# Four blocks of the output projection moved in between the last tiles of the gate merge, and the barrier between the two stages removed

## The chip, the cores and the metric

The kernel runs on the eight cores of one Trainium2 chip. Each core computes one of the eight sequences of the batch, and the cores exchange nothing. The metric is the device time of the slowest core, in microseconds (us).

## The reference

The reference is one decoder block over x of 8 x 2048 x 1024 in float32. An attention branch and a convolution branch are computed from one input projection, and then merged, projected and normalised:

```python
y_attn = o @ w_attn_proj[l]
y_conv = u @ w_conv_proj[l] + b_conv_proj[l]
gate_attn, gate_conv = jnp.split(gates, 2, axis=-1)
merged = jax.nn.sigmoid(gate_attn) * y_attn + jax.nn.sigmoid(gate_conv) * y_conv
out = merged @ w_out[l]
h = layer_norm(DEEPNORM_ALPHA * h + out, post_ln_g[l], post_ln_b[l])
```

Only these lines concern the change. Here `o` and `u` are the finished outputs of the two branches, and `layer_norm` takes mean and variance over the 1024 channels of each token.

## The kernel before

The program is written as a list of operations. `Sched.add` (line 52) appends an operation to the list of its engine and derives its waits from the tiles that it reads and writes and from the PSUM banks that it uses. Each engine then runs its own list strictly in the order in which the Python code appended to it. Transfers that are appended to "pool" are issued by the POOL engine in the same list as POOL's arithmetic. An operation on PE consists of a whole group of matmuls, and all of its waits stand ahead of the first matmul of the group. `soft_barrier` (line 94) makes every later operation of the other engines (not PE) wait for the last operations of all engines and for the last transfers.

The last two stages are the ones that the change touches.

The **gate merge** (lines 870 to 905) runs over m, eight blocks of 128 channels, and inside over t, four tiles of 512 tokens. In this text (m,t) is one such tile. For each tile PE runs one operation `mmC` of 24 matmuls (lines 884 to 890) into four of the eight PSUM banks, alternately banks 0 to 3 and banks 4 to 7. ACT takes two sigmoids (lines 894 and 896), DVE two products (lines 898 and 900), and POOL adds them into `mergedT[:, m, tok]` (line 903). In the names of the profile, `ps` are banks 0 to 3 and `pd` are banks 4 to 7. PE goes from tile to tile without waiting for POOL, since nothing in the stage reads `mergedT`.

The **output projection with its LayerNorm** (lines 907 to 995) runs over 16 blocks n of 128 tokens. It is written as seven steps g0 to g6 per block. `pipeline` (line 198) appends them in slanted order: in pipeline step k it appends g6 of block k-6, then g5 of block k-5, and so on down to g0 of block k.

- g0 loads the next block's rows of x into one of three buffers `xres` (line 921, issued by POOL), runs 16 matmuls of the block into two banks (line 937; PE reads `mergedT` of all eight m at tile t = n // 4), and has DVE form ALPHA times x plus the product, half a block at a time (line 941, called "residual sum" in this text).
- g1 squares the block on ACT and sums it (line 951); g2 is three small DVE operations (lines 957, 962, 964); g3 is a square root on ACT (line 970); g4 is two small DVE operations (lines 975, 976); g5 normalises on ACT (line 982).
- g6 multiplies and adds the two LayerNorm parameters on DVE (lines 989 and 991) and stores the block from SP (line 993).

A load of block n+1 may only start when the residual sum that last used its buffer is done, three blocks earlier. `xres` and the seven `hres` buffers lie over the buffers of the gate merge, and the soft barrier of line 907 keeps them apart.

Of the kernel before, what the change touches and what calls it, by code (L numbers as in the profile page):

```python
# [278 lines left out]
def build(T=SEQ, D=D_MODEL):  # L279
    KC = D // 128  # L280
    NTB = T // 128
    NTT = T // 512
# [34 lines left out]
    def B(i):  # L317
        return ("ps", i)
# [541 lines left out]
    markC2 = A.p  # L860
# [9 lines left out]
    it = 0  # L870
    for m in range(KC):
        wi = wg_next
        if m + 1 < KC:
            wg_next = load_wg(m + 1)
        for t in range(NTT):
            bk = [(it % 2) * 4 + i for i in range(4)]
            sl = it % 2
            it += 1
            tok = slice(t * 512, (t + 1) * 512)

            def mmC(e, wi=wi, m=m, tok=tok, bk=bk):
                ins = None
                for c in range(KC):
                    ins = e.matmul(ps[bk[0]][:, :], wbuf[wi][:, c, 0:128], xT[:, c, tok], start=(c == 0), stop=(c == KC - 1))  # L884
                for c in range(KC):
                    ins = e.matmul(ps[bk[1]][:, :], wbuf[wi][:, c, 128:256], xT[:, c, tok], start=(c == 0), stop=(c == KC - 1))  # L886
                for c in range(4):
                    ins = e.matmul(ps[bk[2]][:, :], wap[:, c, m * 128:(m + 1) * 128], oaT[:, c, tok], start=(c == 0), stop=(c == 3))
                for c in range(4):
                    ins = e.matmul(ps[bk[3]][:, :], wcp[:, c, m * 128:(m + 1) * 128], ucT[:, c, tok], start=(c == 0), stop=(c == 3))  # L890
                return ins
            S.add("pe", mmC, reads=[("w", wi), "wap", "wcp"] + [("oaT", c, t) for c in range(4)] + [("ucT", c, t) for c in range(4)],
                  banks=[B(b) for b in bk])
            S.add("act", lambda e, sl=sl, bk=bk: e.activation(out=sg1[sl][:, :], in_=ps[bk[0]][:, :], func=AF.Sigmoid),  # L894
                  writes=[("sg1", sl)], banks=[B(bk[0])])
            S.add("act", lambda e, sl=sl, bk=bk: e.activation(out=sg2[sl][:, :], in_=ps[bk[1]][:, :], func=AF.Sigmoid),
                  writes=[("sg2", sl)], banks=[B(bk[1])])
            S.add("dve", lambda e, sl=sl, bk=bk: e.tensor_tensor(out=m1[sl][:, :], in0=ps[bk[2]][:, :], in1=sg1[sl][:, :], op=ALU.mult),  # L898
                  reads=[("sg1", sl)], writes=[("m1", sl)], banks=[B(bk[2])])
            S.add("dve", lambda e, sl=sl, bk=bk, m=m: e.scalar_tensor_tensor(out=m2[sl][:, :], in0=ps[bk[3]][:, :], scalar=bcp[:, m:m + 1],  # L900
                                                                             in1=sg2[sl][:, :], op0=ALU.add, op1=ALU.mult),
                  reads=[("sg2", sl), "bcp"], writes=[("m2", sl)], banks=[B(bk[3])])
            S.add("pool", lambda e, sl=sl, m=m, tok=tok: e.tensor_tensor(out=mergedT[:, m, tok], in0=m1[sl][:, :], in1=m2[sl][:, :],  # L903
                                                                        op=ALU.add),
                  reads=[("m1", sl), ("m2", sl)], writes=[("mg", m, t)])

    S.soft_barrier()
    A.p = markC2
    NSL = 7
    NXR = 3  # L910
    xres = [A.alloc("xres", [128, D], F32) for _ in range(NXR)]
    hres = [A.alloc("hres", [128, D], F32) for _ in range(NSL)]
    junk = [A.alloc("junk", [128, D], BF16) for _ in range(2)]
    bst = [A.alloc("bst", [128, 4], F32) for _ in range(NSL)]
    mv = [A.alloc("mv", [128, 2], F32) for _ in range(NSL)]
    nmr = [A.alloc("nmr", [128, 2], F32) for _ in range(NSL)]
    assert A.p <= endB - 2 * 4 * D * 2, (A.p, endB)
# [5 lines left out]
    def g0(n):  # L923
        sl = n % NSL
        t = n // 4
        xs = n % NXR
        if n == 0:
            load_xres(0)
        if n + 1 < NTB:
            load_xres(n + 1)  # L930
        for hf in range(NH2):
            bank = (n * NH2 + hf) % 8

            def mo(e, hf=hf, bank=bank):
# [6 lines left out]
            S.add("dve", lambda e, hf=hf, bank=bank: e.scalar_tensor_tensor(  # L941
                out=hres[sl][:, hf * 512:(hf + 1) * 512], in0=xres[xs][:, hf * 512:(hf + 1) * 512], scalar=ALPHA, in1=ps[bank][:, :],
                op0=ALU.mult, op1=ALU.add, accum_out=bst[sl][:, hf:hf + 1]),
                reads=[("xres", xs)], writes=[("hres", sl, hf), ("bst", sl, hf)], banks=[B(bank)])

    def hk_(sl):
        return [("hres", sl, hf) for hf in range(NH2)]

    def g1(n):
        sl = n % NSL  # L950
        S.add("act", lambda e: e.activation(out=junk[n % 2][:, :], in_=hres[sl][:, :], func=AF.Square, accum_out=bst[sl][:, 2:3]),
              reads=hk_(sl), writes=[("junk", n % 2), ("bst", sl, 2)])

    def g2(n):
        sl = n % NSL
# [60 lines left out]
```

How the kernel before makes its waits and increments, by code:

```python
                def body(eng):  # L168
                    waited = {}
                    for op in self.q[ename]:
                        need = {}
                        for p in op.deps:
                            if need.get(p.sem_key, 0) < p.sig_val:
                                need[p.sem_key] = p.sig_val
                        if op.dma and op.prev_ring is not None:
                            p = op.prev_ring
                            if need.get(p.sem_key, 0) < p.sig_val:
                                need[p.sem_key] = p.sig_val
                        for k, v in need.items():
                            if waited.get(k, 0) < v:
                                eng.wait_ge(sems[k], v)
                                waited[k] = v
                        ins = op.fn(eng)
                        if op.dma:
                            ins.then_inc(sems[op.sem_key], 16)
                        elif op.signal:
                            ins.then_inc(sems[op.sem_key], 1)
```

## Time and profile before

| | |
|---|---|
| Time of the runs shown | 905.77 us, median of 2 (900.61 and 910.92) |
| Profiled execution: its own time | 839.75 us |
| Profiled execution: span of the slowest core | 838.2 us (core 3) |
| PE busy in the span | 728.1 us, 87% |
| DVE busy in the span | 306.8 us, 37% |
| ACT busy in the span | 352.5 us, 42% |
| POOL busy in the span | 130.8 us, 16% |

The profiled execution is a single one, and 66 us shorter than the median of the runs. All rows below are of it. A row of the timeline begins with the start and the duration in us. What stands in brackets at its end is how long the engine sat idle before it, and what ended that. Shares are averages over stages with different limits, so the stage in question is read by itself.

### The profile page before, as it was taken

To read this page: it belongs to the slowest core of one execution; us is meant where nothing else is said; L and a number is where in the kernel's file an instruction comes from. 1 tells how busy PE (TensorE), PEld (TensorE's weight loads), DVE (VectorE), ACT (ScalarE), POOL (GpSimd) and SP (SyncE) were. 2 spreads that over 40 slices of the span, in tenths; PEclk is the share of its full clock that TensorE was granted. 3 is DMA by queue.
4 is the path that set the end of the run, shared out by engine and by line. 5 is a ranking of instruction groups with operands and counts; after the bars stand their busy time and mean duration, and the time that the engine had idled before them with its cause. 6 is when DMAs were issued, how large, how long until landed. Compare 5 with 4: busy or idle time off the path is not lost.

```text
span 838.2 us, 12950 instructions; the slowest of 8 cores (833.4 to 838.2 us)
## 1 busy us (share of the span) xinstructions
PE 728.1 (87%) x4409; PEld 358.0 (43%) x4409; DVE 306.8 (37%) x855; ACT 352.5 (42%) x553; POOL 130.8 (16%) x185
## 2 busy tenths in 40 slices
PE   0689979989999999999898899979599999999920
PEld 0344334446565656544343344434244444444400
DVE  1112211004645466413711315154122222217887
ACT  0122111378888888839012334354122222216453
POOL 3110000001313223210010000002323333321100
PEclk9989989999999999999899999999899999999975
DMA  7961340330000000003072000004622222106753
GB/s 126 140 93 22 71 79 1 51 51 2 2 2 2 3 2 1 2 1 51 1 106 21 1 1 0 1 0 61 84 20 25 26 26 26 13 26 205 230 189 156
DMA packets 39341, 40.22 MB, mean 48 GB/s; under 512 B 22859, under 2 KB 30828, under 8 KB 39276
## 3 DMA queue, kind: packets, MB, share of 16 engines
q0 software_dynamic: 33856, 28.32, 21.7%
q1 hardware_dynamic: 5420, 11.07, 3.9%
q8 instruction: 36, 0.59, 0.3%
q14 instruction: 29, 0.24, 0.1%
HBM read 50.13 MB, written 9.18 MB: 71 GB/s over the span
## 4 chain that ended last, share of the span: by engine, by line
PE 69%; DVE 10%; DMA 9%; issue 6%; ACT 3%; POOL 1%; DVEq 0%; SPq 0%; ACTq 0%; POOLq 0%
PE pd L451 14%; PE ps L786 13%; PE ps L617 6%; PE pd L465 6%; DMA xbst<-x 4%; PE pd L587 4%; PE ps L884 3%; PE pd L886 3%; PE ps L886 3%; PE pd L884 3%; DMA wbuf<-w_in 2%; PE ps L624 2%; DVE hres L989 2%; PE pd L595 2%; DMA gscr<-grep 1%
## 5 line engine op out<-in xcount | busy, mean ns | idle before, releaser
L451 PE MATMUL pd<-xT,wbuf 128*128 128x512 bf16 x640 | 145.0, 388 | 11.8 <-ACT xT L403 5.0
L604 ACT ACTIVATE pT<-pd 128x1024 bf16<-128x1024 f32 (+3 forms) x160 | 138.2, 905 | 23.7 <-PE pd L595 15.6
L786 PE MATMUL ps<-upad,diag 128*128 128x512 bf16 x496 | 111.8, 388 | 4.0 <-DVE diag L737 4.0
L451 PEld LDWEIGHTS pd<-xT,wbuf 128*128 128x128 bf16 x640 | 63.1, 100 | 92.0 <-issue 21.7
L617 PE MATMUL ps<-vaug,pT 128*128 128x130 bf16 x1088 | 89.3, 222 | 0.0
L786 PEld LDWEIGHTS ps<-upad,diag 128*128 128x128 bf16 x496 | 49.0, 99 | 66.3 <-issue 9.9
L617 PEld LDWEIGHTS ps<-vaug,pT 128*128 128x128 bf16 x1088 | 66.6, 98 | 19.1 <-issue 16.8
L587 PE MATMUL pd<-qT,kT 64*128 64x512 bf16 (+3 forms) x320 | 57.7, 356 | 6.6 <-ACT pT L604 5.9
L465 PE MATMUL pd<-wbuf,xT 128*128 128x512 bf16 x256 | 57.5, 388 | 5.6 <-DVE vaug L404 5.6
L903 POOL TENSOR_TENSOR mergedT<-m,m 128x512 bf16<-128x512 f32 x32 | 40.5, 1269 | 77.8 <-DVE m L900 77.8
L794 ACT CAST ybf<-ycf 128x512 bf16<-128x512 f32 x16 | 9.8, 615 | 89.2 <-DVE ycf L791 60.4
L465 PEld LDWEIGHTS pd<-wbuf,xT 128*128 128x128 bf16 x256 | 25.3, 100 | 37.8 <-issue 9.1
L791 DVE TENSOR_SCALAR ycf<-ps,convb 128x512 f32<-128x512 f32 x16 | 12.0, 750 | 76.6 <-PE ps L786 73.4
L894 ACT ACTIVATE sg<-ps 128x512 f32<-128x512 f32 x16 | 9.6, 597 | 72.1 <-PE ps L890 72.1
L884 PE MATMUL ps<-xT,wbuf 128*128 128x512 bf16 x128 | 31.6, 392 | 8.9 <-DMA wbuf<-w_in 8.9
L898 DVE TENSOR_TENSOR m<-ps,sg 128x512 f32<-128x512 f32 x16 | 11.1, 692 | 74.9 <-ACT sg L894 57.7
L669 POOL TENSOR_TENSOR rstd<-rstd,mhalf 128x4 f32<-128x4 f32 x16 | 16.1, 1008 | 131.9 <-DVE rstd L666 131.9
L484 PE MATMUL ps<-ident,xbst 128*128 128x128 bf16 x128 | 12.6, 262 | 27.2 <-DMA xbst<-x 25.9
L894 ACT ACTIVATE sg<-pd 128x512 f32<-128x512 f32 x16 | 9.6, 597 | 63.3 <-PE pd L890 63.3
L898 DVE TENSOR_TENSOR m<-pd,sg 128x512 f32<-128x512 f32 x16 | 11.1, 691 | 54.7 <-ACT sg L894 35.9
L886 PE MATMUL ps<-xT,wbuf 128*128 128x512 bf16 x128 | 30.2, 379 | 0.0
L886 PE MATMUL pd<-xT,wbuf 128*128 128x512 bf16 x128 | 30.2, 379 | 0.0
(126 smaller groups left out, 948.3 us busy)
## 6 DMA issues: line engine op xcount, KB each, us to landing
xres<-x POOLq DMA_DIRECT2D x16, 512.0 KB, 4.6
y<-hres SPq DMA_DIRECT2D x16, 512.0 KB, 3.2
wbuf<-w_in POOLq DMA_DIRECT2D x6, 1024.0 KB, 10.3
wbuf<-w_in POOLq DMA_DIRECT2D x20, 256.0 KB, 4.6
xbst<-x POOLq DMA_DIRECT2D x16, 256.0 KB, 11.0
wout<-w_out POOLq DMA_DIRECT2D x8, 256.0 KB, 9.7
wap<-w_attn_proj POOLq DMA_DIRECT2D x1, 1024.0 KB, 11.7
wcp<-w_conv_proj POOLq DMA_DIRECT2D x1, 1024.0 KB, 16.4
```

What stands on the lines that cost most here:

```text
L451: ins = e.matmul(ps[bank][:, :], wbuf[wi][:, c, mi * 128:(mi + 1) * 128], xT[:, c, t * 512:(t + 1) * 512], start=(c == 0), stop=(c == KC - 1))
L465: ins = e.matmul(ps[bank][:, :], xT[:, c, n * 128:(n + 1) * 128], wbuf[wi][:, c, :], start=(c == 0), stop=(c == KC - 1))
L587: ins = e.matmul(ps[sb[c]][:, 0:ncol], kT[pr, h, j * 128:(j + 1) * 128], qT[pr, h, t * 512 + c0:(t + 1) * 512], start=True, stop=True)
L595: ins = e.matmul(ps[sb[c]][:, off:off + 128], ident[:, :], BT8[:, h, dist, :], start=False, stop=True, skip_group_check=True)
L604: S.add("act", lambda e: e.activation(out=pT2[pi][:, :, 0:ncol], in_=pdv[:, :, 0:ncol], func=AF.Exp, scale=SCALE), writes=[("pT", 0, pi), ...
L617: ins = e.matmul(ps[bank][:, col:col + 130], pT2[pts[c]][:, c, rr * 128 - c0:(rr + 1) * 128 - c0], vaug[:, j, h, :], start=(j == 0 and fir ...
L786: ins = e.matmul(ps[bank][:, :], diag[:, cc, j, :], upad[:, cc, t * 512 + j:t * 512 + j + 512], start=(j == 0), stop=(j == CONV_K - 1))
L884: ins = e.matmul(ps[bk[0]][:, :], wbuf[wi][:, c, 0:128], xT[:, c, tok], start=(c == 0), stop=(c == KC - 1))
L886: ins = e.matmul(ps[bk[1]][:, :], wbuf[wi][:, c, 128:256], xT[:, c, tok], start=(c == 0), stop=(c == KC - 1))
L894: S.add("act", lambda e, sl=sl, bk=bk: e.activation(out=sg1[sl][:, :], in_=ps[bk[0]][:, :], func=AF.Sigmoid), writes=[("sg1", sl)], banks= ...
L898: S.add("dve", lambda e, sl=sl, bk=bk: e.tensor_tensor(out=m1[sl][:, :], in0=ps[bk[2]][:, :], in1=sg1[sl][:, :], op=ALU.mult), reads=[("sg ...
L903: S.add("pool", lambda e, sl=sl, m=m, tok=tok: e.tensor_tensor(out=mergedT[:, m, tok], in0=m1[sl][:, :], in1=m2[sl][:, :], op=ALU.add), re ...
```

## The change

The code of g0 to g6 is moved ahead of the gate merge and is unchanged but for the lines below. The steps of the pipeline become a list `fsteps` of 22 functions. The first four of them (steps 0 to 3) are called inside the gate merge, right after tile (7,0) has been appended, the other 18 after the gate merge. The soft barrier is gone. As the tiles of the gate merge are still in use, most new tiles get memory of their own: there are two `xres` buffers in place of three, one `junk` in place of two, and two of the seven `hres` buffers still lie over tiles of the gate merge and wait for these (`after=sgm_keys`).

```diff
+    NSL = 7
+    NXR = 2
+    hres = [A.alloc("hres", [128, D], F32) for _ in range(5)]
+    hres += [A.alloc_at("hres", [128, D], F32, markC2 + k * 4 * D) for k in range(2)]
+    xres = [A.alloc("xres", [128, D], F32) for _ in range(NXR)]
+    junk = [A.alloc("junk", [128, D], BF16) for _ in range(1)] * 2
...
+    sgm_keys = [(k, i) for k in ("sg1", "sg2", "m1", "m2") for i in range(2)]
...
+                reads=[("xres", xs)], writes=[("hres", sl, hf), ("bst", sl, hf)], banks=[B(bank)],
+                after=sgm_keys if sl >= 5 else ())
...
+    def fstep(step):
+        def run():
+            for si in reversed(range(len(fstages))):
+                i = step - si
+                if 0 <= i < NTB:
+                    fstages[si](i)
+        return run
+    fsteps = [fstep(k) for k in range(NTB + len(fstages) - 1)]
...
-    S.soft_barrier()
-    A.p = markC2
-    NSL = 7
-    NXR = 3
...
+            if m == KC - 1 and t == 0:
+                for st_ in fsteps[:4]:
+                    st_()
+
+    for st_ in fsteps[4:]:
+        st_()
```

Three places show the order. PE comes first, at the last four tiles of the gate merge, which in the kernel before run on to the end of the program like this (x32 are two blocks, four PSUM banks):

```order
 L888 MATMUL pd<-oaT_46,wap_123 128x512 x4
 L890 MATMUL pd<-ucT_47,wcp_124 128x512 x4
 L937 MATMUL ps<-wout_126,mergedT_125 128x512 x32
 L937 MATMUL pd<-wout_126,mergedT_125 128x512 x32
 L937 MATMUL ps<-wout_126,mergedT_125 128x512 x32
```

In the changed kernel PE has this around tile (7,0), whose last row is the first one here:

```order
 L990 MATMUL ps<-ucT_47,wcp_124 128x512 x4
 L900 MATMUL ps<-wout_126,mergedT_125 128x512 x32
 L900 MATMUL pd<-wout_126,mergedT_125 128x512 x32
 L984 MATMUL pd<-xT_43,wbuf_44 128x512 x8
 L986 MATMUL pd<-xT_43,wbuf_44 128x512 x8
 L988 MATMUL pd<-oaT_46,wap_123 128x512 x4
 L990 MATMUL pd<-ucT_47,wcp_124 128x512 x4
```

Blocks 0 to 3 now stand between the tiles (7,0) and (7,1), and three tiles with 72 matmuls have come behind them. Tile (7,1) uses the banks `pd`, which blocks 2 and 3 fill just ahead of it.

The second place is POOL at the end of the gate merge. Before, the loads of x all stand behind the last addition:

```order
 L903 TENSOR_TENSOR mergedT_125<-m_89_131,m_91_133 128x512
 L903 TENSOR_TENSOR mergedT_125<-m_90_132,m_92_134 128x512
 L921 DMA xres_135<-x 128x1024
 L921 DMA xres_136<-x 128x1024
 L921 DMA xres_137<-x 128x1024
```

In the changed kernel it reads as follows, from the addition of tile (7,0) on:

```order
 L1003 TENSOR_TENSOR mergedT_125<-m_89_131,m_91_133 128x512
 L884 DMA xres_142<-x 128x1024
 L884 DMA xres_143<-x 128x1024
 L884 DMA xres_142<-x 128x1024
 L884 DMA xres_143<-x 128x1024
 L884 DMA xres_142<-x 128x1024
 L1003 TENSOR_TENSOR mergedT_125<-m_90_132,m_92_134 128x512
 L1003 TENSOR_TENSOR mergedT_125<-m_89_131,m_91_133 128x512
 L1003 TENSOR_TENSOR mergedT_125<-m_90_132,m_92_134 128x512
 L884 DMA xres_143<-x 128x1024
```

The loads of blocks 0 to 4 stand ahead of the additions of (7,1) to (7,3), and the load of block 5 is the first one behind them.

The third place is DVE. In the changed kernel it runs these rows from the products of tile (7,0) on (`bst`, `mv` and `nmr` are the small statistics):

```order
 L1000 SCALAR_TENSOR_TENSOR m_91_133<-ps,bcp_64,sg_87_129 128x512
 L904 SCALAR_TENSOR_TENSOR hres_135,bst_145<-xres_142,ps 128x512 x2
 L904 SCALAR_TENSOR_TENSOR hres_136,bst_146<-xres_143,ps 128x512 x2
...
 L904 SCALAR_TENSOR_TENSOR hres_137,bst_147<-xres_142,pd 128x512 x2
...
 L904 SCALAR_TENSOR_TENSOR hres_138,bst_148<-xres_143,pd 128x512 x2
 L998 TENSOR_TENSOR m_90_132<-pd,sg_86_128 128x512
```

The four residual sums and six small operations have come ahead of the products of the tiles (7,1) to (7,3). All multiplications and additions of g6 stay behind the gate merge.

## Rows read from the trace of the kernel before

**Rows 1.** Spans and clock of cores and dies (us, mean granted clock).
```profile
core 3: 838.2 us, clock 0.957
die 0 (median of its cores): 836.0 us, clock 0.954
die 1 (median of its cores): 835.6 us, clock 0.957
```
**Rows 2.** Windows: busy us of PE, PEld, DVE, ACT, POOL; clock; DMA share, GB/s.
```profile
740.00:750.00 10.00, 10.00 (x48) 4.51 (x46) 2.70 (x4) 2.17 (x4) 2.53 (x2) 1.00 0.00 1
750.00:760.00 10.00, 10.00 (x48) 4.55 (x47) 2.75 (x10) 0.07 (x1) 2.18 (x4) 1.00 0.46 160
770.00:780.00 10.00, 10.00 (x48) 4.51 (x46) 8.90 (x23) 5.54 (x9) 1.22 (x3) 1.00 0.75 236
810.00:820.00 10.00, 0.00 (x0) 0.00 (x0) 9.00 (x23) 5.15 (x8) 0.00 (x0) 0.50 0.26 106
```
**Rows 3.** Timeline of DVE, last tile, first and sixth residual sum, two multiplications.
```profile
746.83 0.74 DVE L900 SCALAR_TENSOR_TENSOR m<-pd,bcp,sg 128x512 f32<-128x512 f32 x1
...
756.93 0.69 DVE L941 SCALAR_TENSOR_TENSOR hres<-xres,ps 128x512 f32<-128x512 f32 x1 [9.36 <-issue]
757.54 0.08 DVE L941 DVE_READ_ACCUMULATOR hres<-xres,ps 128x1 f32 x1
...
768.04 0.69 DVE L941 SCALAR_TENSOR_TENSOR hres<-xres,ps 128x512 f32<-128x512 f32 x1 [0.20 <-DMA xres<-x]
...
812.83 1.22 DVE L989 TENSOR_TENSOR hres<-hres,lng 128x1024 f32<-128x1024 f32 x1
...
817.62 1.22 DVE L989 TENSOR_TENSOR hres<-hres,lng 128x1024 f32<-128x1024 f32 x1
```
**Rows 4.** The chain that ended last, around the sixth residual sum.
```profile
763.30 4.58 DMA xres<-x
768.27 0.38 issue
768.65 0.69 DVE hres L941 x3
```
**Rows 5.** Timeline of PE, the last four tiles and the first four blocks.
```profile
729.52 1.89 PE L884 MATMUL pd<-xT,wbuf 128*128 128x512 bf16 x8
...
734.70 1.89 PE L884 MATMUL ps<-xT,wbuf 128*128 128x512 bf16 x8
...
745.06 7.07 PE L937 MATMUL ps<-wout,mergedT 128*128 128x512 bf16 x32
751.97 7.07 PE L937 MATMUL pd<-wout,mergedT 128*128 128x512 bf16 x32
758.87 7.07 PE L937 MATMUL ps<-wout,mergedT 128*128 128x512 bf16 x32
```
**Rows 6.** Timeline of POOL, additions of tiles (7,0) and (7,3), loads.
```profile
732.18 1.27 POOL L903 TENSOR_TENSOR mergedT<-m,m 128x512 bf16<-128x512 f32 x1 [3.91 <-DVE m L900]
...
748.01 1.26 POOL L903 TENSOR_TENSOR mergedT<-m,m 128x512 bf16<-128x512 f32 x1 [4.20 <-DVE m L900]
750.47 1.65 POOL L921 DMA_DIRECT2D xres<-x  x3 [1.20 <-issue]
758.79 0.53 POOL L921 DMA_DIRECT2D xres<-x  x1 [6.67 <-DVE hres L941]
```
**Rows 7.** The tile xres, its transfers.
```profile
DMA to landing us min/median/max: 3.7/4.6/6.2
```
**Rows 8.** Timeline of ACT, last sigmoid and first square root.
```profile
745.81 0.59 ACT L896 ACTIVATE sg<-pd 128x512 f32<-128x512 f32 x1
...
762.14 1.28 ACT L970 ACT_TABLE_LOAD   x1
763.43 0.29 ACT L970 ACTIVATE nmr<-nmr,epsb 128x1 f32<-128x1 f32 x1
```
**Rows 9.** Timeline of PE after a long wait in the gate merge.
```profile
598.64 3.27 PE L884 MATMUL ps<-xT,wbuf 128*128 128x512 bf16 x8 [8.89 <-DMA wbuf<-w_in]
601.75 1.89 PE L886 MATMUL ps<-xT,wbuf 128*128 128x512 bf16 x8
```
**Rows 10.** Windows after the last matmul: us, PE busy, clock, DMA share, GB/s.
```profile
801.00:802.00 1.00, 0.69 (x4) 1.00 0.84 332
805.00:806.00 1.00, 0.00 (x0) 1.00 0.89 135
806.00:807.00 1.00, 0.00 (x0) 0.64 0.90 369
807.00:808.00 1.00, 0.00 (x0) 0.50 0.91 373
```
**Rows 11.** Transfers of the page: count, KB each, median us to landing.
```profile
xbst<-x POOLq DMA_DIRECT2D x16, 256.0 KB, 11.0
```

More of the change, by code:

```diff
@@ L868, in build @@
         S.add("pool", lambda e, c=c: e.dma_start(out=wout[:, c, :], in_=wout_d[c * 128:(c + 1) * 128, :]), writes=[("wout", c)], dma=True)
[L870 to L905, printed above, removed]
@@ L907, in build @@
-    S.soft_barrier()
-    A.p = markC2
     NSL = 7
-    NXR = 3
+    NXR = 2
+    hres = [A.alloc("hres", [128, D], F32) for _ in range(5)]
+    hres += [A.alloc_at("hres", [128, D], F32, markC2 + k * 4 * D) for k in range(2)]
     xres = [A.alloc("xres", [128, D], F32) for _ in range(NXR)]
-    hres = [A.alloc("hres", [128, D], F32) for _ in range(NSL)]
-    junk = [A.alloc("junk", [128, D], BF16) for _ in range(2)]
+    junk = [A.alloc("junk", [128, D], BF16) for _ in range(1)] * 2
     bst = [A.alloc("bst", [128, 4], F32) for _ in range(NSL)]
@@ L943, in g0 @@
                 op0=ALU.mult, op1=ALU.add, accum_out=bst[sl][:, hf:hf + 1]),
-                reads=[("xres", xs)], writes=[("hres", sl, hf), ("bst", sl, hf)], banks=[B(bank)])
+                reads=[("xres", xs)], writes=[("hres", sl, hf), ("bst", sl, hf)], banks=[B(bank)],
+                after=sgm_keys if sl >= 5 else ())
     def hk_(sl):
@@ L950, in g1 @@
         sl = n % NSL
-        S.add("act", lambda e: e.activation(out=junk[n % 2][:, :], in_=hres[sl][:, :], func=AF.Square, accum_out=bst[sl][:, 2:3]),
-              reads=hk_(sl), writes=[("junk", n % 2), ("bst", sl, 2)])
+        S.add("act", lambda e: e.activation(out=junk[0][:, :], in_=hres[sl][:, :], func=AF.Square, accum_out=bst[sl][:, 2:3]),
+              reads=hk_(sl), writes=[("junk", 0), ("bst", sl, 2)])
     def g2(n):
@@ L993, in g6 @@
         S.add("sp", lambda e: e.dma_start(out=y_d[n * 128:(n + 1) * 128, :], in_=hres[sl][:, :]), reads=hk, writes=[("y", n)], dma=True)
-    pipeline(NTB, [g0, g1, g2, g3, g4, g5, g6])
+    fstages = [g0, g1, g2, g3, g4, g5, g6]
+    def fstep(step):
[6 more added lines that the diff above has]
+    fsteps = [fstep(k) for k in range(NTB + len(fstages) - 1)]
@@ new lines, in build, with mmC @@
+    it = 0
+    for m in range(KC):
+        wi = wg_next
+        if m + 1 < KC:
+            wg_next = load_wg(m + 1)
+        for t in range(NTT):
+            bk = [(it % 2) * 4 + i for i in range(4)]
+            sl = it % 2
+            it += 1
+            tok = slice(t * 512, (t + 1) * 512)
+            def mmC(e, wi=wi, m=m, tok=tok, bk=bk):
+                ins = None
+                for c in range(KC):
+                    ins = e.matmul(ps[bk[0]][:, :], wbuf[wi][:, c, 0:128], xT[:, c, tok], start=(c == 0), stop=(c == KC - 1))
+                for c in range(KC):
+                    ins = e.matmul(ps[bk[1]][:, :], wbuf[wi][:, c, 128:256], xT[:, c, tok], start=(c == 0), stop=(c == KC - 1))
+                for c in range(4):
+                    ins = e.matmul(ps[bk[2]][:, :], wap[:, c, m * 128:(m + 1) * 128], oaT[:, c, tok], start=(c == 0), stop=(c == 3))
+                for c in range(4):
+                    ins = e.matmul(ps[bk[3]][:, :], wcp[:, c, m * 128:(m + 1) * 128], ucT[:, c, tok], start=(c == 0), stop=(c == 3))
+                return ins
+            S.add("pe", mmC, reads=[("w", wi), "wap", "wcp"] + [("oaT", c, t) for c in range(4)] + [("ucT", c, t) for c in range(4)],
+                  banks=[B(b) for b in bk])
+            S.add("act", lambda e, sl=sl, bk=bk: e.activation(out=sg1[sl][:, :], in_=ps[bk[0]][:, :], func=AF.Sigmoid),
+                  writes=[("sg1", sl)], banks=[B(bk[0])])
+            S.add("act", lambda e, sl=sl, bk=bk: e.activation(out=sg2[sl][:, :], in_=ps[bk[1]][:, :], func=AF.Sigmoid),
+                  writes=[("sg2", sl)], banks=[B(bk[1])])
+            S.add("dve", lambda e, sl=sl, bk=bk: e.tensor_tensor(out=m1[sl][:, :], in0=ps[bk[2]][:, :], in1=sg1[sl][:, :], op=ALU.mult),
+                  reads=[("sg1", sl)], writes=[("m1", sl)], banks=[B(bk[2])])
+            S.add("dve", lambda e, sl=sl, bk=bk, m=m: e.scalar_tensor_tensor(out=m2[sl][:, :], in0=ps[bk[3]][:, :], scalar=bcp[:, m:m + 1],
+                                                                             in1=sg2[sl][:, :], op0=ALU.add, op1=ALU.mult),
+                  reads=[("sg2", sl), "bcp"], writes=[("m2", sl)], banks=[B(bk[3])])
+            S.add("pool", lambda e, sl=sl, m=m, tok=tok: e.tensor_tensor(out=mergedT[:, m, tok], in0=m1[sl][:, :], in1=m2[sl][:, :],
+                                                                        op=ALU.add),
+                  reads=[("m1", sl), ("m2", sl)], writes=[("mg", m, t)])
+            if m == KC - 1 and t == 0:
+                for st_ in fsteps[:4]:
+                    st_()
```

## The prediction

> **What bounds the kernel now.** I read the spans first, then the windows over the last 100 us, then the timelines of DVE, POOL and PE at the seam between the two stages, and last the chain of waits. The cores lie within a few us of each other, so one core stands for all [rows 1]. The windows show two stages with different limits [rows 2]. From 740 to 750 us PE is busy all the time at full clock and DVE for 2.7 of 10 us: the gate merge is bound by PE. From 770 on DVE is busy for 8.9 to 9.0 of 10 us, and PE's work runs out: the output stage is bound by DVE. There the distance between the same operation of two blocks is 817.62 - 812.83 = 4.79 us [rows 3], while PE needs 6.91 us for two blocks, 3.45 for one (751.97 - 745.06) [rows 5]. At the seam DVE has a hole: it ends the last tile at 746.83 + 0.74 = 747.57 and begins the first residual sum at 756.93 [rows 3]. POOL could issue the first loads of x only at 750.47, behind the last addition and the barrier [rows 6].
>
> The end does not hang on the first residual sum, though, but on the sixth, that of block 5. The chain of waits runs through its load, issued at 763.30 and landed 4.58 us later [rows 4], and DVE starts it at 768.04 [rows 3]. From there DVE goes through the remaining blocks in order until the end. This list of operations is the same in the changed kernel. So the question is one number: when does the residual sum of block 5 start?
>
> **What the change makes of it, step by step.** I keep the times of the trace up to the last matmul of tile (7,0), at 729.52, where tile (7,1) now starts [rows 5].
>
> 1. Wait A on PE. Block 0 reads what POOL adds for (7,0), and that ends at 732.18 + 1.27 = 733.45 [rows 6]. Before, PE had 15.5 us of other tiles to cover that chain through ACT, DVE and POOL; now nothing lies between, and all of PE's list stands behind it. With 0.05 us for the signal PE starts at 733.5: 4.0 us lost.
> 2. Blocks 0 to 3 take PE twice 6.91 us [rows 5]: 13.8 us, until 747.3. This is work that PE would do anyway, but it now delays tiles (7,1) to (7,3).
> 3. Wait B on PE. Tile (7,1) needs the four banks of blocks 2 and 3, so it waits for both of their residual sums, and these wait for loads. The loads of blocks 0 and 1 go out at 733.5, right behind the addition, and land after about 4.6 us [rows 7], at 738.1. A residual sum of a block takes two halves of 0.61 plus the end, 1.3 us [rows 3]. With two buffers the load of block 2 waits for block 0 and that of block 3 for block 1. From the end of a residual sum to the issue pass 0.5 to 0.6 us (758.79 against the 758.2 at which block 0 ended [rows 3, 6]). Block 0 ends at 739.6, load 2 goes at 740.2 and lands at 744.8. Block 1 ends with PE's block 1 at 741.2, load 3 lands at 746.4. Then block 3's second half only waits for PE at 747.3 and ends at 748.3. Wait B is 1.0 us. With landings of 6.2 us throughout it would be 3.5, with 3.7 it would be 0.9; I take the median's.
> 4. The tiles (7,1) to (7,3) take 745.06 - 729.52 = 15.5 us as before and end at 763.8, that is 18.8 us later. The last addition shifts with them, from 748.01 + 1.26 = 749.27 [rows 6] to 768.1.
> 5. Load 5 now stands behind that addition on POOL, although its buffer has been free since 748. It goes out at 768.1, where before it went at 763.30. After 768.04 - 763.30 = 4.74 us, as before, the residual sum of block 5 starts at 772.8. That is **4.8 us later** than now. The bounds of the landing make it 3.9 to 6.4, with the wait B of 3.5 up to 8.9.
>
> What the change gives is real but goes unused: DVE no longer sits from 747.57 to 756.93, and five residual sums are out of the way early. But in the gate merge DVE is not what PE waits for, and after it DVE comes to block 5 at about 769.3 (products end at 747.57 + 18.8 = 766.4, block 4 follows PE's 763.8 + 3.45, then 1.3 and small operations) and waits 3.5 us for the load.
>
> Costed at nothing: ACT changes its function tables twice more, 1.28 us each [rows 8], once ahead of the first square root and once back to the sigmoid. The first lies in PE's blocks, the second delays the addition of (7,1), which PE needs only 15 us later. Were that cover gone, each would cost its 1.28. The next square root waits for sigmoid and table until 745.81 + 0.59 + 18.8 + 1.28 = 766.5, ahead of the load. With two buffers in the later blocks a load has about 8 us from the end of one residual sum to the start of the next but one, against 4.6 plus 0.6. The single `junk` only orders ACT's own operations. The stores keep their place behind g6.
>
> The sum: 839.75 + 4.8 = 844.5 us for the profiled execution. The runs shown are 7.9% longer (905.77), and no row tells where. If that factor lies on PE's work, the terms grow with it; 4.8 becomes 5.2. **Predicted: 911 us**, 0.6% above the median. What a measurement can tell from no change is about 2%, 18 us.
>
> **One more term, weighed.** PE's clock is at 2.4 GHz through the gate merge. After the last matmul at about 801.7 it still stands there in the window from 805 to 806, with PE idle for over 3 us, and in the one from 807 on it is at 1.2 GHz [rows 10]. After an idle 8.9 us the first eight matmuls took 3.27 us in place of 1.89 [rows 9]. Wait A is 4.0 us, nearer to the first of these, so I take no loss; if the clock falls, PE's blocks 0 and 1 start at the lower level and lose about 1.4, or up to 2.0 us.
> The Trainium skill, "TensorE: Matmul & The Clock Gate", section "HAM oscillation — how this bites in real kernels", speaks against a change like this one: where a group of matmuls ends in a wait of some us, the next group starts at the low clock, each time. By that rule the sum would be 846 instead of 844.5. Rows 9 agree with it for a long wait, rows 10 do not for the length of this one.
>
> **The rivals.**
> - The clock falls in wait A. For it: the two lengths are close, and other cores may be elsewhere. Against: rows 10. 844.5 + 1.7 gives 846.2, scaled 913. Chance 0.16.
> - Faster: PE does not stand still, since the addition of (7,0) and the loads come sooner than read here, and DVE starts block 5 as soon as it gets there. Without waits A and B and the load's 3.5 us it would start at 764.3, 3.7 us earlier than now: 836, scaled 902. For it: the hole of 9.4 us on DVE is there. Against: the order on PE and POOL leaves nothing to run during the chain of (7,0), whose length is in rows 6. Chance 0.10. More than that the change can't give, as DVE's list behind block 5 stays.
> - Slower, by the loads: with two buffers, two blocks cannot pass faster than one round of residual sum (1.3), issue (0.6) and landing. At a landing of about 7.7 us that round is as long as two blocks of DVE (9.58); above, every block pays half of the excess. The transfers of x at the start of the program took 11.0 us in the middle [rows 11]: a block would take 6.5 us, ten blocks 17 us more, with the 4.8 861 us, scaled 929. For it: the same rows are read by all cores' queues while stores go out. Against: all 16 loads of this stage landed within 6.2 us [rows 7]. Chance 0.07.
> - The change doesn't do what it says: PE is already busy all the time in the gate merge [rows 2], so nothing is overlapped on PE, and the work is only reordered. That is half of my forecast; with wait A and the load's new place taken away it would be no change at all, 906. It has no chance of its own.
> - The runs of the changed kernel lie at the level of the profiled execution, near 845, for a reason that no row shows. Chance 0.05.
>
> **How the numbers follow.** The forecast has 0.62. Its own range is 839.75 + 3.9 to 8.9, scaled 910 to 915, and with the scatter of the runs (5 us to either side of the median) 905 to 920. The range takes in the faster rival less the scatter and the clock rival with the upper bound of wait B: 897 to 923. Outside remain the slow loads and the level of the last rival. Faster by over 2% (below 888) is only that last one and a rest, 0.06; slower by over 2% (above 924) the slow loads and some scatter, 0.09; within 2% 0.85.
>
> **What would show it.** In the changed profile PE should have one gap of about 4 us ahead of block 0, one of about 1 us ahead of tile (7,1), and the clock beside the first tells the clock rival. The last addition should end about 19 us later than now. Load 5 should be issued right behind it, and DVE should stand for 3 to 4 us ahead of block 5's residual sum, then go at 4.79 us per block. It is wrong if block 5 starts before 768, if DVE waits for loads in later blocks, or if PE's second gap is several us long.

## The result and the profile after

The changed kernel takes 848.92 us (median of 13 runs), the kernel before 841.32 us (median of 12 runs of the same comparison). The ratio is 1.0092, with a 95% interval of 1.0066 to 1.0119: slower by about 0.9%, some 7.7 us. The ratio leaves out the slow runs: three of the twelve, among them the two on which the prediction was based (900.61 and 910.92), and four of the thirteen, in which the cores of one die show a lower granted clock (0.812 to 0.840 on cores 0 to 3 in the one of 946.4 us, 0.953 to 0.959 on the others). The other nine runs of before lie between 838 and 846, at the level of the profiled execution. The forecast of 911 us therefore missed its range; its sign held, and its ratio (+0.6%) is two thirds of the measured one.

The profiled execution of the changed kernel took 848.92 us. Its spans, which answer to [rows 1]:

```profile
core 5: 847.4 us, clock 0.953
...
die 0 (median of its cores): 839.8 us, clock 0.958
die 1 (median of its cores): 842.8 us, clock 0.954
```

The windows of core 5 answer to [rows 2] (columns: us, busy us of PE, PEld, DVE, ACT and POOL, clock, DMA share, GB/s):

```profile
750.00:760.00 10.00, 9.05 (x43) 3.95 (x42) 1.39 (x4) 2.27 (x4) 0.53 (x1) 1.00 0.18 52
770.00:780.00 10.00, 10.00 (x48) 4.51 (x46) 6.71 (x22) 7.41 (x12) 2.83 (x4) 1.00 0.42 108
810.00:820.00 10.00, 0.89 (x5) 0.20 (x2) 8.89 (x25) 5.15 (x8) 1.06 (x2) 0.77 0.66 218
```

The gate merge is still bound by PE and the last stretch by DVE. What is new is a hole on DVE from 770 to 780. The timeline of PE at the seam (start, duration, line, operation; in brackets the idle time before it and what ended it) answers to [rows 5]:

```profile
729.83 1.03 PE L990 MATMUL ps<-ucT,wcp 128*128 128x512 bf16 x4
735.72 9.28 PE L900 MATMUL ps<-wout,mergedT 128*128 128x512 bf16 x32 [4.86 <-issue]
744.83 7.07 PE L900 MATMUL pd<-wout,mergedT 128*128 128x512 bf16 x32
752.85 1.89 PE L984 MATMUL pd<-xT,wbuf 128*128 128x512 bf16 x8 [0.95 <-DVE hres L904]
...
768.39 7.07 PE L900 MATMUL ps<-wout,mergedT 128*128 128x512 bf16 x32
```

Ahead of block 0 PE stands for 4.86 us, then blocks 0 and 1 take 9.28 us where two blocks take 7.07, and ahead of tile (7,1) PE stands for 0.95 us. POOL answers to [rows 6]:

```profile
733.36 1.26 POOL L1003 TENSOR_TENSOR mergedT<-m,m 128x512 bf16<-128x512 f32 x1 [3.91 <-DVE m L1000]
734.56 1.14 POOL L884 DMA_DIRECT2D xres<-x  x2
...
771.05 1.28 POOL L1003 TENSOR_TENSOR mergedT<-m,m 128x512 bf16<-128x512 f32 x1 [3.99 <-DVE nmr L939]
772.26 0.57 POOL L884 DMA_DIRECT2D xres<-x  x1
```

The additions of (7,0) and (7,3) now lie 37.69 us apart, and load 5 goes out right behind the second one, at 772.26. On DVE, where the last row is the first half of block 5's residual sum (compare [rows 3]):

```profile
771.43 0.91 DVE L940 SCALAR_TENSOR_TENSOR nmr<-mv,nmr 128x1 f32<-128x1 f32 x1 [0.46 <-DVE nmr L939]
...
777.38 0.69 DVE L904 SCALAR_TENSOR_TENSOR hres<-xres,ps 128x512 f32<-128x512 f32 x1 [2.19 <-DMA xres<-x]
```

The cores reach tile (7,0) at different times, so I measure all kernels from the start of that tile's addition on POOL, on each core, and take the median of the eight cores: the last addition (7,3), the start of block 5's residual sum, and the end of the span.

| kernel | (7,3) | block 5 | end | ratio to before, 95% |
|---|---|---|---|---|
| before | 15.83 | 35.27 | 105.38 | |
| after | 37.33 | 42.68 | 112.80 | 1.0092 [1.0066, 1.0119] |
| not moved | 15.84 | 36.35 | 106.19 | 1.0014 [1.0004, 1.0025] |
| behind (7,1) | 29.28 | 34.50 | 104.54 | 0.9998 [0.9984, 1.0012] |
| load 5 early | 37.36 | 41.58 | 112.24 | 1.0072 [1.0049, 1.0095] |
| PE kept busy | 35.52 | 40.67 | 110.93 | 1.0070 [1.0045, 1.0094] |
| w_out first | 36.69 | 42.21 | 112.49 | one run |
| behind (7,1), load 5 early | 29.28 | 33.50 | 103.52 | 0.9975 [0.9961, 0.9989] |

After against before, the end comes 7.42 us later and block 5 starts 7.41 us later: the whole loss is there when block 5 starts, as the prediction said it would be.

### The profile page after: what moved, and what is told of

It reads as the page before. It is cut to its first block, busy times and chain, and to the rows that moved or that the text cites. A ratio compares the mean times of both kernels' runs of the same rounds, so it can differ in the third digit from the quotient of the medians.

```text
span 847.4 us, 12877 instructions; the slowest of 8 cores (837.3 to 847.4 us)
## 1 busy us (share of the span) xinstructions
PE 733.3 (87%) x4409; PEld 358.6 (42%) x4409; DVE 307.9 (36%) x855; ACT 355.6 (42%) x555; POOL 130.7 (15%) x185
## 4 chain that ended last, share of the span: by engine, by line
PE 71%; DVE 10%; DMA 8%; issue 6%; ACT 3%; POOL 1%; DVEq 0%; SPq 0%; ACTq 0%; POOLq 0%
PE pd L451 14%; PE ps L786 13%; PE ps L617 6%; PE pd L465 6%; DMA xbst<-x 4%; PE pd L587 4%; PE ps L984 3%; PE ps L986 3%; PE pd L984 3%; PE pd L986 3%; PE ps L900 3%; DMA wbuf<-w_in 2%; PE ps L624 2%; DVE hres L953 2%; PE pd L595 2%
## 5 line engine op out<-in xcount | busy, mean ns | idle before, releaser
L451 PE MATMUL pd<-xT,wbuf 128*128 128x512 bf16 x640 | 148.8, 395 | 9.8 <-ACT xT L403 5.0
L984 PE MATMUL ps<-xT,wbuf 128*128 128x512 bf16 x128 | 31.9, 394 | 9.9 <-DMA wbuf<-w_in 9.9
L900 PE MATMUL ps<-wout,mergedT 128*128 128x512 bf16 x128 | 30.5, 400 | 4.9 <-issue 4.9
L984 PE MATMUL pd<-xT,wbuf 128*128 128x512 bf16 x128 | 30.2, 379 | 0.9 <-DVE hres L904 0.9
```

The lines of the kernel that those rows point to most:

```text
L451: ins = e.matmul(ps[bank][:, :], wbuf[wi][:, c, mi * 128:(mi + 1) * 128], xT[:, c, t * 512:(t + 1) * 512], start=(c == 0), stop=(c == KC - 1))
```

## The experiments

**Not moved.** The memory layout of the change, two `xres` buffers and no barrier, but no step inside the gate merge.

```diff
-            if m == KC - 1 and t == 0:
-                for st_ in fsteps[:4]:
-                    st_()
...
-    for st_ in fsteps[4:]:
+    for st_ in fsteps:
```

> The changed kernel without the move: all steps come after the gate merge; the barrier is gone and the two x buffers, the single junk and the new places of the tiles stay. Theory A: the gate merge ends when it did before, loads go out 1.2 us earlier, two buffers make up for that, block 5 starts within 1 us of before, ratio 0.997 to 1.003. Theory B (two buffers cost the time): ratio 1.006 to 1.010 as in the changed kernel.

841.49 us, ratio 1.0014: the new layout costs 0.8 us at the end (106.19 against 105.38). The changed kernel ends 6.6 us behind this one (112.80), so most of its loss comes from the place of the four blocks. (Where an expectation here says that the clock fell on five of the eight cores of the changed kernel, the rows of all cores correct it: it fell on all eight, and blocks 0 and 1 took 8.73 to 9.46 us.)

**Behind tile (7,1).** The same four steps one tile later, so that PE has (7,1) to run while the chain of (7,0) goes through ACT, DVE and POOL.

```diff
-            if m == KC - 1 and t == 0:
+            if m == KC - 1 and t == 1:
```

> The four steps are called after tile (7,1) instead of (7,0), so that PE has a tile to run while POOL finishes (7,0). Theory A (PE's idle time behind (7,0), 5.0 us on the slowest core, and the clock that falls in it on five of eight cores, delay the last tiles): PE has no gap ahead of block 0, all matmuls at full clock, tile (7,2) needs banks that are free early, so the last addition comes 13.8 us later than before instead of 21.8, load 5 goes out about when it did before, and the time is that of the kernel before, ratio 0.997 to 1.003 to it. Theory B (the two x buffers and the late loads cost the time, wherever the blocks stand): the gap goes, but DVE waits for the loads all the same, ratio stays at 1.006 to 1.010.

839.54 us, ratio 0.9998. The timeline of PE (core 5) has no gap any more, neither ahead of block 0 nor ahead of the next tile, and the blocks run at 7.07:

```profile
737.51 1.03 PE L990 MATMUL pd<-ucT,wcp 128*128 128x512 bf16 x4
738.37 7.07 PE L900 MATMUL ps<-wout,mergedT 128*128 128x512 bf16 x32
745.28 7.07 PE L900 MATMUL pd<-wout,mergedT 128*128 128x512 bf16 x32
752.19 1.89 PE L984 MATMUL ps<-xT,wbuf 128*128 128x512 bf16 x8
```

(7,3) comes 8.05 us earlier than in the changed kernel, and the end 8.26 us earlier. This one edit takes back the whole loss, and it removes both waits and the fall of the clock together.

**PE kept busy.** To separate the clock from the wait: 18 matmuls whose result nobody reads, into a bank of the next group, fill the wait ahead of block 0.

```diff
+                def keep(e):
+                    ins = None
+                    for _ in range(18):
+                        ins = e.matmul(ps[4][:, :], ident[:, :], xT[:, 0, 0:512], start=True, stop=True)
+                    return ins
+                S.add("pe", keep, reads=["ident"], banks=[B(4)])
                 for st_ in fsteps[:4]:
```

> As the changed kernel, but PE runs 18 matmuls without use (3.9 us at full clock) into a free bank while it waits for tile (7,0). The wait for the addition stays as long; the clock does not fall. If the clock accounts for 2.2 us on the slowest core: blocks 0 and 1 take 7.07 us on all cores instead of 8.7 to 9.5 on five of them, the spread between the cores shrinks, and the time falls by 1.5 to 2.5 us against the changed kernel, ratio 1.006 to 1.008. If the clock's fall is hidden behind the loads, no change, ratio 1.009.

845.92 us, ratio 1.0070. The timeline of PE (core 3):

```profile
734.95 4.05 PE L1010 MATMUL pd<-xT,ident 128*128 128x512 bf16 x18
739.98 7.07 PE L900 MATMUL ps<-wout,mergedT 128*128 128x512 bf16 x32 [0.98 <-issue]
```

Block 0 starts as late as in the changed kernel, but at the full clock. The end comes 1.87 us earlier: that is the share of the clock. The times alone don't show it, as the interval of the ratio (1.0045 to 1.0094) overlaps that of the changed kernel; the traces do: (7,3) comes at 35.49 to 35.52 on all eight cores, where the changed kernel has 37.16 to 37.90. What remains of the shift of (7,3), 35.52 - 15.83 = 19.69 us, is the 13.8 us of the four blocks, 0.95 of wait B, and 4.9 of wait A.

**w_out first.** In the list of waits of block 0, the pieces of `wout`, which are long there, are named ahead of the `mergedT` tiles.

```diff
-            S.add("pe", mo, reads=[("mg", c, t) for c in range(KC)] + [("wout", c) for c in range(KC)], banks=[B(bank)])
+            S.add("pe", mo, reads=[("wout", c) for c in range(KC)] + [("mg", c, t) for c in range(KC)], banks=[B(bank)])
```

> As the changed kernel, but block 0's group of matmuls lists the eight pieces of the weight w_out ahead of the merged tiles, so that PE gets through those eight waits (all long over) before it meets the addition of (7,0). In the changed kernel 1.09 us passed from the end of that addition to PE's first matmul, where other engines follow POOL in 0.2. If the eight waits behind it are that time: PE starts 0.2 to 0.4 us after the addition's end, the gap falls from 4.9 to 4.0-4.2 us, and the addition of (7,3) comes 36.4 us behind that of (7,0) instead of 37.3, if the clock falls as before. If it is something that PE needs to start again after standing: 4.9 us as before.

One run, 847.57 us. The gap is 4.01 us on all eight cores instead of 4.86 to 4.89, and PE starts 0.25 us behind the end of POOL's addition instead of 1.10 to 1.13. Block 0 and 1 in the timelines of PE, of cores 4, 7 and 6 in this order:

```profile
728.05 8.75 PE L900 MATMUL ps<-wout,mergedT 128*128 128x512 bf16 x32 [4.01 <-POOL mergedT L1003]
...
727.77 7.07 PE L900 MATMUL ps<-wout,mergedT 128*128 128x512 bf16 x32 [4.01 <-POOL mergedT L1003]
...
734.60 9.97 PE L900 MATMUL ps<-wout,mergedT 128*128 128x512 bf16 x32 [4.01 <-POOL mergedT L1003]
```

So 0.85 us of wait A were waits that were already satisfied and stood behind the last open one. At the end only 0.3 us of it is seen in the median: on core 7 the clock did not fall at all, on four others blocks 0 and 1 took 9.49 to 9.97 us, longer than the 8.73 to 9.46 in the changed kernel. So with the shorter gap the clock's part differs from core to core, and one run doesn't settle what the order alone is worth at the end.

**Load 5 early.** Wait A stays, and load 5 is issued ahead of the additions of (7,1) to (7,3).

```diff
                 for st_ in fsteps[:4]:
                     st_()
+                load_xres(5)
```

> As the changed kernel, but the load of block 5 is issued right behind the load of block 4, ahead of the additions of (7,1) to (7,3). DVE stood 2.2 us for it on the slowest core and 0.9 to 1.5 us on the others. Theory A: that wait disappears and nothing else moves, 1 to 2 us less than the changed kernel, ratio 1.006 to 1.009 to the kernel before. Theory B: the loads are the cost, the time falls by 5 us or more, ratio below 1.004.

845.15 us, ratio 1.0072 (its interval overlaps that of the changed kernel). In the traces block 5 starts 1.10 us earlier and the end comes 0.56 us earlier. POOL issues load 5 at 750.03, and DVE (core 2) goes from block 4 to block 5 without a wait for it:

```profile
770.26 0.68 DVE L909 SCALAR_TENSOR_TENSOR hres<-xres,ps 128x512 f32<-128x512 f32 x1
...
771.97 0.69 DVE L909 SCALAR_TENSOR_TENSOR hres<-xres,ps 128x512 f32<-128x512 f32 x1
```

Block 5 nevertheless starts 6.3 us later than in the kernel before: PE and DVE are late themselves by then. Without the wait for the load only about 1 us is won there; behind it stands the lateness of the lists themselves.

**Both edits**, first in one run, then in twelve.

> The four steps behind tile (7,1) and the load of block 5 ahead of the last additions, both edits in one. From the addition of (7,0) to the end 105.4 us pass in the kernel before, 112.8 in the changed kernel, 104.5 with the steps behind (7,1) alone. DVE there still stood 0.9 to 1.7 us for load 5. Theory A: block 5 starts 1 us earlier than in that run, the end comes at about 103.5 to 104.

836.54 us in one run, with an end at 103.67.

> The kernel with both edits (blocks 0 to 3 behind tile (7,1), load 5 issued right behind the steps of blocks 0 to 3), now timed against the kernel before. Measured from the addition of tile (7,0), its end came at 103.67 us where the kernel before has 105.38 and the changed kernel 112.80. Theory A (nothing but wait A, the waits on w_out in it, the fallen clock and the place of load 5 on POOL costs anything): 1.7 us of 840, a ratio of 0.997 to 0.999, with an end at 103.5 to 104. Rival B (the gain of the one look was scatter between cores, the seam has no slack to give): 0.9995 to 1.003.

836.98 us against 839.11 of the kernel before, ratio 0.9975 [0.9961, 0.9989]; the end at 103.52, 1.9 us earlier than before. This is a small gain, but its interval lies below 1. POOL (core 2) issues load 5 ahead of the additions of (7,2) and (7,3), and DVE does not wait for it:

```profile
751.82 0.53 POOL L889 DMA_DIRECT2D xres<-x  x1 [1.95 <-DVE hres L909]
756.08 1.26 POOL L1008 TENSOR_TENSOR mergedT<-m,m 128x512 bf16<-128x512 f32 x1 [3.73 <-DVE m L1005]
759.97 1.27 POOL L1008 TENSOR_TENSOR mergedT<-m,m 128x512 bf16<-128x512 f32 x1 [2.63 <-DVE nmr L944]
```
```profile
761.87 0.69 DVE L909 SCALAR_TENSOR_TENSOR hres<-xres,ps 128x512 f32<-128x512 f32 x1
...
764.20 0.69 DVE L909 SCALAR_TENSOR_TENSOR hres<-xres,ps 128x512 f32<-128x512 f32 x1
```

**Three attempts to get more out of the move**, each of which I expected to be faster and was wrong about.

The whole LayerNorm of blocks 0 to 3 inside the gate merge: g0 to g3 behind tile (7,1), the rest behind (7,2).

```diff
-            if m == KC - 1 and t == 0:
-                for st_ in fsteps[:4]:
-                    st_()
+            if m == KC - 1 and t == 1:
+                part(0, 4, 0, 4)
+            if m == KC - 1 and t == 2:
+                part(0, 4, 4, 10)
```

> Blocks 0 to 3 behind tile (7,1), and all of their LayerNorm (g1 to g6) behind tile (7,2), so that DVE gets 12 to 13 us of its work done while PE runs the last two tiles; the other twelve blocks go through the seven steps after the gate merge. Theory A says that the end is set by when DVE is done, and the changed kernel moved only 6 us of DVE's work forward: now about 12 us leave the end, some of which the new start of the pipeline and the late products of (7,3) take back. Ratio to the kernel before 0.988 to 0.996. If the end hung on PE or on the loads, it would stay at 1.000.

844.74 us, ratio 1.0059 [1.0037, 1.0081]. The engines run their lists in order, so that LayerNorm stands ahead of the sigmoids and products of (7,3). PE had finished (7,3) at 760.37; its sigmoids come at 770.48, its banks are late for block 6, its addition and the load behind it too, and DVE stands 4.68 us for that load ahead of block 5. PE, then POOL, then DVE (core 3):

```profile
771.22 8.41 PE L900 MATMUL pd<-wout,mergedT 128*128 128x512 bf16 x32 [3.95 <-ACT sg L1000]
```
```profile
774.15 1.27 POOL L1009 TENSOR_TENSOR mergedT<-m,m 128x512 bf16<-128x512 f32 x1 [13.99 <-DVE m L1006]
775.36 1.09 POOL L884 DMA_DIRECT2D xres<-x  x2
```
```profile
779.90 0.69 DVE L904 SCALAR_TENSOR_TENSOR hres<-xres,ps 128x512 f32<-128x512 f32 x1 [4.68 <-DMA xres<-x]
```

The milder form: g0 to g5 of blocks 0 to 3 and load 5 behind (7,1), g6 of blocks 0 and 1 behind (7,2), g6 of blocks 2 and 3 behind (7,3).

```diff
+            if m == KC - 1 and t == 1:
+                part(0, 4, 0, 9, 6)
+                load_xres(5)
+            if m == KC - 1 and t == 2:
+                g6(0)
+                g6(1)
...
+    g6(2)
+    g6(3)
+    part(4, NTB, 4, NTB + len(fstages) - 1, 7)
```

> Blocks 0 to 3 behind tile (7,1) with g0 to g5 all appended there, load 5 right behind them, g6 of blocks 0 and 1 behind tile (7,2), g6 of blocks 2 and 3 behind tile (7,3), then the rest as before. It tests the reading of the missed variant (the LayerNorm of blocks 0 to 3 may move into the holes of DVE and ACT if it does not stand ahead of a tile's sigmoids and products for long). Theory A: the two g6 take 4.9 us of DVE out of the stage that DVE bounds, and tile (7,3)'s products come at most 1 to 2 us later, which nobody waits for, since load 5 no longer stands behind them: 4 to 6 us less than the version with both edits, 831 to 834 against 839 before, ratio 0.989 to 0.994. Rival B (the identities and square roots of block 3 stand ahead of tile (7,2)'s sigmoids, its banks come free late, PE stops and the following blocks slip as in the missed variant): ratio 0.997 to 1.006.

843.34 us, ratio 1.0043 [1.0026, 1.0060]. On DVE (core 3) the multiplications and additions of g6 run early, but then block 4 waits behind those of blocks 2 and 3, and blocks 6 to 8 follow with no g6 between them and stand for their loads:

```profile
772.72 0.68 DVE L909 SCALAR_TENSOR_TENSOR hres<-xres,ps 128x512 f32<-128x512 f32 x1
...
778.62 0.69 DVE L909 SCALAR_TENSOR_TENSOR hres<-xres,pd 128x512 f32<-128x512 f32 x1 [2.78 <-DMA xres<-x]
...
781.29 0.69 DVE L909 SCALAR_TENSOR_TENSOR hres<-xres,pd 128x512 f32<-128x512 f32 x1 [0.76 <-DMA xres<-x]
...
784.66 0.69 DVE L909 SCALAR_TENSOR_TENSOR hres<-xres,ps 128x512 f32<-128x512 f32 x1 [1.13 <-DMA xres<-x]
```

Measured as in the table, block 5 starts at 43.68 and the end comes at 108.4, where the version with both edits has 33.50 and 103.52. Block 5 comes 10.2 us later, about the time of the four g6 that now stand ahead of it (2.45 us each), so nothing is won there; the three waits, 4.67 us, are about what is lost at the end. That with more than two buffers for x a gain would be left was not tried. Two of the moved additions also take longer, 2.10 us instead of 1.23, beside POOL's additions, which take 2.11 instead of 1.26 (core 3, DVE and then POOL):

```profile
761.17 2.10 DVE L960 TENSOR_TENSOR hres<-hres,lnb 128x1024 f32<-128x1024 f32 x1
```
```profile
760.08 2.11 POOL L1014 TENSOR_TENSOR mergedT<-m,m 128x512 bf16<-128x512 f32 x1 [8.69 <-DVE m L1011]
```

Spreading the output blocks over the whole stage: the tiles t = 0 to 2 of all m first, then t = 3 of all m with one or two blocks behind each, the weights loaded twice.

```diff
-    for m in range(KC):
+    cnt = [1, 1, 2, 1, 2, 1, 2, 0]
+    seq = [(m, (0, 1, 2)) for m in range(KC)] + [(m, (3,)) for m in range(KC)]
+    for q, (m, ts) in enumerate(seq):
...
+            if t == 3:
+                advance(cnt[m])
```

Not shown: the blocks use PSUM banks 4 to 7 only, there are five `hres` buffers, g6 follows three steps behind g0, and each half of a weight buffer has a dependency of its own.

> The gate merge runs in two groups: all eight m for the tiles t = 0 to 2, then all m for t = 3, with the weights of w_in loaded a second time. Twelve token blocks are then ready for the output projection, ten of them are put between the tiles of the second group, one or two at a time, and g6 follows three steps behind g0 instead of six. PE has the same matmuls, DVE works beside the second group, and only six blocks are left for the end. By DVE's time per block: 15 to 20 us less than before, ratio 0.976 to 0.984. If the second loading of the weights holds PE up (10 us per pair of loads against 8.6 us of work where a tile is followed by one block), less: 0.985 to 0.995.

848.89 us, ratio 1.0098 [1.0061, 1.0134]. The second loading of the weights does not keep up. PE (core 0) waits for it, and the first eight matmuls of the tile behind a wait take 3.5 us instead of 1.89:

```profile
718.24 3.54 PE L991 MATMUL ps<-xT,wbuf 128*128 128x512 bf16 x8 [3.61 <-DMA wbuf<-w_in]
...
776.38 3.49 PE L991 MATMUL ps<-xT,wbuf 128*128 128x512 bf16 x8 [5.47 <-DMA wbuf<-w_in]
```

These two waits are 9.1 us. A gain of 15 to 20 us was expected and some 8 us were lost; where the rest of that distance lies was not followed.

**The addition of lnb on POOL.** On top of both edits; it was to relieve DVE, which bounds the end.

```diff
-        S.add("dve", lambda e: e.tensor_tensor(out=hres[sl][:, :], in0=hres[sl][:, :], in1=lnb_bc[:, :], op=ALU.add),
+        S.add("pool", lambda e: e.tensor_tensor(out=hres[sl][:, :], in0=hres[sl][:, :], in1=lnb_bc[:, :], op=ALU.add),
...
+            if 0 < step < NTB - 1:
+                load_xres(step + 1)
             for si in reversed(range(len(fstages))):
```

> The same kernel, and in g6 the addition of lnb moved from DVE to POOL, with each load of x issued at the beginning of its step, ahead of that addition. It tests the reading that the end is set by DVE's list alone once block 5 has started (4.79 us per block, of which this addition is 1.23 with about 0.1 around it). Theory A: per block 3.4 to 3.7 us instead of 4.79, near PE's 3.45, so over the eleven blocks with a residual sum some 10 to 14 us less, and in the tail behind the last residual sum POOL (about 2.5 us for 1024 elements, estimated from 1.26 for 512) takes the place of DVE: time 824 to 832, ratio 0.980 to 0.990. Rival B (two buffers for x do not keep up with 3.5 us per block: residual sums 1.3, issue 0.6, landing 4.6 make 6.5 us per two blocks and any longer landing stops DVE): DVE waits for loads in most blocks, 4.2 to 4.8 us per block, ratio 0.990 to 1.000. Rival C (POOL's additions slow DVE's own, or stand ahead of the loads): ratio above 1.000.

850.59 us, ratio 1.0152 [1.0127, 1.0176]: rival C, 13.6 us more than the version without it (836.98). DVE and POOL of core 0, around one block:

```profile
799.67 1.22 DVE L958 TENSOR_TENSOR hres<-hres,lng 128x1024 f32<-128x1024 f32 x1
...
801.07 2.33 DVE L945 SCALAR_TENSOR_TENSOR nmr<-mv,nmr 128x1 f32<-128x1 f32 x1
...
805.37 1.22 DVE L958 TENSOR_TENSOR hres<-hres,lng 128x1024 f32<-128x1024 f32 x1
```
```profile
801.04 2.34 POOL L960 TENSOR_TENSOR hres<-hres,lnb 128x1024 f32<-128x1024 f32 x1 [0.17 <-DVE nmr L944]
```

The same DVE operation in the version with both edits (core 0):

```profile
798.47 0.16 DVE L945 SCALAR_TENSOR_TENSOR nmr<-mv,nmr 128x1 f32<-128x1 f32 x1
```

This operation on one column takes 2.33 us instead of 0.16: it begins with POOL's addition and ends with it. So DVE is rid of 1.23 us and stands 2.17 us longer here, and a block takes 805.37 - 799.67 = 5.70 us instead of 4.79. The loads (rival B) are not the cause: from block 6 on DVE is idle for at most 0.5 us ahead of a block's residual sum (core 0).

## Why the prediction was near in the ratio and wrong in the time

**The level.** The step that failed is the last one of the sum: 844.5 was scaled by 7.9% to the median of two runs, "and no row tells where" the other 66 us are. The factor does not belong to the kernel: in the comparison the kernel before has a median of 841.32, 1.6 us above its profiled execution. Unscaled, the sum of 844.5 lies 4.4 us under the measured 848.92; the rival that says "near 845" had a chance of 0.05 and was what happened. The ratio is near although the time is 62 us off, since the prediction scaled both kernels alike. Below the level the steps give 4.8 us and 7.6 were measured; the difference is mostly wait A and the clock.

**Step 1, wait A, mis-sized.** Taken as 4.0 us, measured 4.86 to 4.89. The chain through ACT, DVE and POOL was read rightly (the gap is 4.01 us with the waits in the other order). The 0.05 us from the end of the addition to PE's start stand in no row; 1.10 to 1.13 were measured. What I left out is the 0.85 us that PE needs for the other waits in its list, named behind the tile that comes last.

**The clock, mis-judged.** I gave a fall of the clock 0.16 and took no loss, since after the last matmul PE stood for over 3 us at the full clock [rows 10]. Those rows are of core 3 alone. On the eight cores of the same trace the clock reaches the lower level 2.2 to 5.2 us behind the last matmul, on six of them sooner than the 4.0 us of wait A, so the trace spoke for this rival. Core 6, whose last matmul ends at 796.90 (us, PE busy, clock, DMA share, GB/s):

```profile
798.00:799.00 1.00, 0.00 (x0) 1.00 1.01 414
799.00:800.00 1.00, 0.00 (x0) 0.56 0.23 90
```

In the changed kernel it fell on all eight cores. PE's windows around the gap (core 5, last matmul ends at 730.86):

```profile
732.00:733.00 1.00, 0.00 (x0) 1.00 0.00 0
733.00:734.00 1.00, 0.00 (x0) 0.70 0.00 0
734.00:735.00 1.00, 0.00 (x0) 0.50 0.00 0
...
739.00:740.00 1.00, 1.00 (x4) 0.50 0.10 29
740.00:741.00 1.00, 1.00 (x6) 0.89 0.00 0
```

It goes to the lower level, 1.2 GHz, between 733 and 734, while PE stands idle, and comes back during block 0. So it is on cores 0, 5, 6 and 7, where blocks 0 and 1 take 9.02 to 9.46 us. On cores 1 to 4 it falls 0.2 to 0.5 us after block 0 has begun, and the two blocks take 8.73 to 8.75. Core 3, where block 0 begins at 731.64:

```profile
731.00:732.00 1.00, 0.36 (x1) 0.82 0.12 20
732.00:733.00 1.00, 1.00 (x4) 0.50 0.88 246
```

The price, 1.87 us, lies inside the bounds given for that rival (1.4 to 2.0).
The Trainium skill, "TensorE: Matmul & The Clock Gate", section "HAM oscillation — how this bites in real kernels", says that a group of matmuls behind a wait of some us starts at the low clock. The windows of core 5 agree with it, with blocks 0 and 1 at 9.28 us in place of 7.07; those of core 3 only in part, as block 0 begins there at the full clock. By that rule the sum was 846.

**Steps 2 and 3, right but for the clock.** Blocks 2 and 3 take 7.07 us as before, wait B is 0.95 us against 1.0.

**Step 4, too small by 2.7 us.** The last addition moved by 21.5 us (37.33 - 15.83), predicted 18.8. About 0.9 of the difference is wait A and 1.9 the clock.

**Step 5, right in kind, wrong in the weight of the load.** Load 5 is issued right behind that addition, DVE stands for it (2.19 us on core 5, 0.87 to 1.49 on the others, where I had 3.5), and from there the list runs as before: the end moved by 7.42 us, block 5 by 7.41, predicted 4.8. But the load was not the only late thing. Issued early it gives back 1.10 us at block 5 and 0.56 at the end, since PE's and DVE's own lateness stands just behind it. In the kernel before, too, DVE stood only 0.01 to 0.35 us for it (0.20 in [rows 3]): the load ended the chain there, but DVE's own list came almost as late. What I called the cause of the 4.8 us was the last of several delays that all hang on the place right behind (7,0): one tile later the end is 0.84 us earlier than before, with load 5 still in its place.

**Costed at nothing.** For the table loads rightly: the blocks, the two waits and the clock (13.8, 4.9, 0.95 and 1.9 us) already make up the 21.5 us by which (7,3) moved. For the second buffer not quite: the new layout as a whole costs 0.8 us. **The faster rival** was right in what it needed, PE that does not stand still and a load that is early: with both edits 1.9 us are won, of the 3.7 that it promised.

## What to carry to other kernels

Where work is moved ahead of its old place, look at what stands between it and the producer of its inputs: one tile of other work in between decided here between 1.009 and 1.000. Work pulled forward also needs its buffers and loads there, and what it stands ahead of in the same lists is delayed with it; the two variants with an early LayerNorm lost to that. Where a forecast hangs on how one core behaved, as here on the clock, the same rows of the other seven are to be read too. And an estimate made from a profile is to be given at the profile's own level.

## What the runs showed of the hardware

- DVE and POOL hold each other up: a DVE operation with one column, which reads two tiles in SBUF, lasts as long as POOL's addition beside it (2.33 and 2.34 us). In the changed kernel the same operation shows 0.91 us at 771.43, beside POOL's 1.28 from 771.05, and ends with it. In the milder form of the early LayerNorm POOL's addition takes 2.11 us instead of 1.26 beside DVE's multiplication, and DVE's next addition 2.10 instead of 1.23. The Trainium skill, "SBUF — State Buffer", section "Terms", states that the two engines share a pair of ports that one instruction holds for its whole length; these rows agree.
- Waits that are already satisfied cost PE 0.85 us for eight of them when they stand behind the one that comes last (a gap of 4.86 us against 4.01 with the order reversed, one run, all eight cores).
- When the clock falls differs from core to core. In the kernel before it reached the lower level 2.2 to 5.2 us behind the last matmul, in the changed kernel 2.3 to 5.4 us behind the last matmul ahead of block 0, on four cores after PE had begun again. With a gap of 4.01 us it fell on seven cores and not on the eighth; with the matmuls that filled most of the gap it fell on none.
